# Feed-forward activation buffers moved 384 bytes up in SBUF

**Profiler page.** The page is one execution under the profiler, slowest core; times in us unless marked ns, Lnnn a source line. Parts: engine busy times, 40 slices in busy tenths (PEclk is TensorE's granted clock), DMA queues, the critical chain, the costliest instruction groups (busy, mean ns, idle before and its releaser), DMA issues.

```text
span 2302.2 us, 27398 instructions
## 1 busy us (share of the span) xinstructions
PE 2256.7 (98%) x10271; PEld 1858.0 (81%) x10271; DVE 1289.2 (56%) x1555; ACT 1054.8 (46%) x1356; POOL 40.9 (2%) x43
## 2 busy tenths in 40 slices
PE   6999999999999999999999998999999999999997
PEld 5788888888888888888878877888888888888886
DVE  3677755555555445545546564777555556545554
ACT  4464444444444334444445544444445554443443
POOL 0000000000000000000000120000000000000000
PEclk9999999999999999999999999999999999999999
DMA  6564466666566666656656654656655556666553
GB/s 203 160 177 131 125 203 184 188 187 191 186 189 189 186 191 192 189 186 191 187 165 202 187 154 161 189 175 196 191 176 169 166 167 186 194 193 210 184 192 101
DMA packets 283093, 413.89 MB, mean 180 GB/s; under 512 B 21309, under 2 KB 145993, under 8 KB 282473
## 3 DMA queue, kind: packets, MB, share of 16 engines
q1 hardware_dynamic: 280976, 406.32, 57.9%
q10 hardware_dynamic: 2010, 6.12, 0.8%
HBM read 410.28 MB, written 2.10 MB: 179 GB/s over the span
## 4 chain that ended last, share of the span: by engine, by line
PE 80%; issue 17%; DVE 1%; ACT 1%; DMA 0%; ACTq 0%; POOL 0%; POOLq 0%; DVEq 0%
PE acc L906 25%; PE acc L908 25%; PE acc L907 25%; PE tp L922 2%; PE mx L1030 1%; PE tp L1041 1%; PE mx L1057 1%; DVE w_lo L1173 0%; PE mx L986 0%; DMA vec_raw<-in_qk_conv_b 0%; ACT junk L568 0%; ACT xa_hi L560 0%; PE mx L1052 0%; DVE OUT L1677 0%; DVE xa_lo L1190 0%
## 5 line engine op out<-in xcount | busy, mean ns | idle before, releaser
L1173 DVE TENSOR_TENSOR w_lo<-raw,w_hi 128x1024 fp32r<-128x1024 f32 (+3 forms) x788 | 949.2, 1210 | 798.0 <-ACT w_hi L546 797.2
L546 ACT CAST w_hi<-raw 128x1024 fp32r<-128x1024 f32 (+3 forms) x788 | 805.2, 1027 | 922.7 <-PE acc L908 912.1
L906 PE MATMUL acc<-w_hi,xa_hi 128*128 128x512 f32 x2240 | 884.4, 395 | 4.2 <-DVE w_lo L1173 2.8
L908 PE MATMUL acc<-w_hi,xa_lo 128*128 128x512 f32 x2240 | 872.7, 390 | 0.0
L907 PE MATMUL acc<-w_lo,xa_hi 128*128 128x512 f32 x2240 | 872.0, 389 | 0.0
L906 PEld LDWEIGHTS acc<-w_hi,xa_hi 128*128 128x128 f32 x2240 | 420.9, 188 | 92.8 <-issue 4.1
L908 PEld LDWEIGHTS acc<-w_hi,xa_lo 128*128 128x128 f32 x2240 | 420.5, 188 | 88.6
L907 PEld LDWEIGHTS acc<-w_lo,xa_hi 128*128 128x128 f32 x2240 | 421.1, 188 | 85.2 <-issue 1.0
L906 PE MATMUL acc<-w_hi,xb_hi 128*128 128x512 f32 (+1 forms) x400 | 155.1, 388 | 4.3 <-DVE w_lo L1173 4.3
L908 PE MATMUL acc<-w_hi,xb_lo 128*128 128x512 f32 (+1 forms) x400 | 154.0, 385 | 0.0
L907 PE MATMUL acc<-w_lo,xb_hi 128*128 128x512 f32 (+1 forms) x400 | 153.9, 385 | 0.0
(11 more groups left out here) (211 smaller groups left out, 1095.4 us busy)
## 6 DMA issues: line engine op xcount, KB each, us to landing
raw<-in_w_in SPq DMA_DIRECT2D x192, 512.0 KB, 4.2
raw<-in_ffn_w_in SPq DMA_DIRECT2D x352, 256.0 KB, 2.9
raw<-in_gla_w_in SPq DMA_DIRECT2D x96, 512.0 KB, 3.8
raw<-in_ffn_w_out SPq DMA_DIRECT2D x88, 512.0 KB, 3.7
raw<-in_w_in SPq DMA_DIRECT2D x128, 256.0 KB, 3.0
raw<-in_gla_w_out SPq DMA_DIRECT2D x32, 512.0 KB, 4.2
raw<-in_ple_w_gate SPq DMA_DIRECT2D x32, 512.0 KB, 4.2
raw<-in_w_proj_mlstm SPq DMA_DIRECT2D x32, 512.0 KB, 3.9
```

What stands on the lines that cost most here:

```text
L546: nc.scalar.copy(w_hi[:, hl, 0:kc * job.w], raw[:, slot, 0:kc * job.w]).then_inc(hi_ready, 1)
L906: nc.tensor.matmul(a[t][:, 0:w], xh, hi, start=first, stop=False)
L908: ins = nc.tensor.matmul(a[t][:, 0:w], xl, hi, start=False, stop=last)
L1173: nc.vector.tensor_tensor(w_lo[:, hl, 0:kc * job.w], raw[:, slot, 0:kc * job.w], w_hi[:, hl, 0:kc * job.w].bitcast(F32), ALU.subtract) \
```

**Old kernel.**

| what | value |
|---|---|
| time, median of 3 runs (lowest, highest) | 2307.2 us (2304.74, 2307.3) |
| the profiled execution's own time | 2304.34 us |
| its span | 2302.2 us |
| TensorE matmuls busy | 2256.7 us, 98% |
| TensorE weight loads busy | 1858.0 us, 81% |
| VectorE busy | 1289.2 us, 56% |
| ScalarE busy | 1054.8 us, 46% |
| granted TensorE clock, mean | 0.997 of full speed |
| HBM, mean over the span | 179 GB/s read and written |
| matmul `acc<-w_hi,xa_hi` (x2240), least / median / most | 389 / 389 / 797 ns |
| weight load `acc<-w_hi,hid_hi` (x352), median | 188 ns |
| weight load `acc<-w_hi,yb_hi` (x64), median | 188 ns |

**Reference program.**

```python
D_FF = 5632          # ((8 * 2048 + 3 * 256 - 1) // (3 * 256)) * 256

def swiglu(hn, w_in, w_out):
    gate, up = jnp.split(jnp.einsum('btd,de->bte', hn, w_in), 2, axis=-1)
    return jnp.einsum('btf,fd->btd', jax.nn.silu(gate) * up, w_out)

h = h + swiglu(rmsnorm(h, ffn_norm[i]), ffn_w_in[i], ffn_w_out[i])
gate = jax.nn.sigmoid(jnp.einsum('btd,de->bte', rmsnorm(h, ple_norm[i]), ple_w_gate[i]))
h = h + gate * jnp.einsum('btk,kd->btd', p[i], ple_w_proj[i])
```

**Modification.** The buffers of the hidden units (`hid_hi`, `hid_lo`), those of the transposed `p` (`pT_hi`, `pT_lo`) and the broadcast norm weight `fn_bc` begin 384 bytes further up. Their offset now leaves the same remainder to 512 (`NC` is 512) as that of `w_hi`. Before, it was 128 bytes above that remainder; the buffers `xa`, `xb` are at the remainder of `w_hi`, and `yb`, which isn't moved, is 256 above it. No instruction is added or taken away.

```diff
-        w_hi, _ = own("w_hi", [P, HL_SLOTS, 2 * NC], F32R, HL_SLOTS * 4096)
+        w_hi, w_hi_at = own("w_hi", [P, HL_SLOTS, 2 * NC], F32R, HL_SLOTS * 4096)
...
-        o = phase
+        hid_at = phase + (w_hi_at - phase) % NC
+        o = hid_at
         hid_hi = at("hid_hi", [P, 24, T], F32R, o); o += 24576
         hid_lo = at("hid_lo", [P, 24, T], F32R, o); o += 24576
         assert o - ov <= room, (o - ov, room)
 
-        pT_hi = at("pT_hi", [P, 2, T], F32R, phase + 20 * 1024)
-        pT_lo = at("pT_lo", [P, 2, T], F32R, phase + 24576 + 20 * 1024)
+        pT_hi = at("pT_hi", [P, 2, T], F32R, hid_at + 20 * 1024)
+        pT_lo = at("pT_lo", [P, 2, T], F32R, hid_at + 24576 + 20 * 1024)
         p_tok = at("p_tok", [P, 2, T], F32, gates_at)
         PPJ = at("PPJ", [P, 2, D], F32, phase)
-        fn_bc = at("fn_bc", [P, D], F32, phase + 24576)
+        fn_bc = at("fn_bc", [P, D], F32, hid_at + 24576)
```

**Predicted.** TensorE was taken to bound the kernel where the change acts, so 1104 matmuls x 5.7 ns = 6.3 us all came off 2307.2 us, giving 2300.9 us, range 2298.0 to 2304.2.

**Effect.** New time over old: 0.9977, so close to no change.

The changed kernel took 2300.22 us (median of 17 runs, 2297.39 to 2303.42) where the kernel before took 2305.39 us (17 runs, 2302.61 to 2308.58): ratio 0.9977, 95% interval 0.9969 to 0.9984. It is 5.2 us faster, and the interval leaves out 1. The profiled execution took 2300.64 us with a span of 2298.5 us, 3.7 us less than the span of before.

A forecast was written before the change was run, and what follows sets the result against it.

The forecast's parts named there:

- Faster by over 0.2%: For the whole kernel's time, the outcome given chance 0.68, against 0.28 within 0.2% and 0.04 slower.
- Step 1: Hidden-buffer matmuls start every 232.4 ns, the pooled branch's every 226.7 ns; the 5.7 ns difference is the gain per matmul.
- Step 2: The p buffer's 3 x 16 matmuls also gain 5.7 ns each, counted among the 1104 concerned.
- Step 3: All 6.3 us lie on the path, since TensorE is last to finish around these stages and others have slack.
- Step 4: Hidden and p buffers, at the longer pace, begin 128 bytes above the rings' remainder to 512; the others at 0 or 256.
- The prediction's rival: The remainder isn't what slows hidden and p matmuls; pace stays 232.4 ns, time 2307 us; chance 0.28 for within 0.2%.
- Step 5: Weight loads take 188 ns in both groups, so the 5.7 ns loss lies where a load and a running matmul meet.

**Why the prediction came out right, and where its steps were off.**

"The rings" are the buffers `w_hi` and `w_lo`, from which TensorE reads the moving operand; "128 above the rings" means that a buffer's offset in SBUF, less that of `w_hi`, leaves 128 when divided by 512.

**The main cause.** The changed kernel took 2300.22 us against 2305.39, because the 1056 matmuls whose stationary operand is the hidden buffer start every 226.7 ns instead of every 232.4 ns. Their stages shrank from 470.7 to 464.9 us, 5.8 us, in a kernel where TensorE is busy for 98% of the span and ScalarE spends 909 of its 920 us of idle time ahead of its copies waiting for the matmuls. What sets the pace is the distance in SBUF between the stationary buffer and the rings. With the rings moved by 128 bytes, the hidden buffer left where it was and the other stationary buffers kept at their remainders to 512, the hidden buffer got the better pace (226.7 ns), while the matmuls on `xa` and the pooled branch's buffer fell to 232.4 ns and the kernel took 2341.49 us. With everything moved by 128 bytes together nothing changed (470.8 us).

**The forecast of the time.** A gain of 6.3 us was forecast, and 5.2 us were measured between the medians (3.7 to 7.1 us by the interval). That the forecast of 2300.9 us lies within 0.7 us of 2300.22 is partly luck: it started from 2307.2, the median of three runs, 1.8 us above the median of 17, and the gain was 1.1 us too large. "Faster by over 0.2%" came true narrowly, with 0.23%. At the same mean granted clock of 0.997 (rounded to three places), nine executions of the kernel before have a median of 2304.01 us and seven of the changed one 2297.79 us, 6.2 us apart.

**Step 1, the pace is read from two stages of the trace before: right.** 5.7 ns forecast, 232.4 - 226.7 = 5.7 ns measured, and 1056 x 5.7 ns = 6.0 us for the hidden buffer against 5.8 measured.

**Step 2, the p buffer's 48 matmuls bring 0.3 us: the pace is right, the gain doesn't show in the time.** At full clock their starts are nearer too: 11 distances took 2.56 us before and 2.49 us after. But the stage took 16.9 us before and 17.0 us after. TensorE waits 3.51 us in it for weights in both kernels, and the granted clock in the 10 us about that wait was 0.83 before and 0.86 after, with distances of about 0.43 us behind it. With the hidden and p buffers moved by only 128 bytes, which gives the same pace, the wait was 3.50 us, the clock stayed at 1.00 and the stage took 15.4 us (1188.3 to 1203.7 us). So the clock moves this stage by about 1.6 us between executions, five times the forecast term. How much of the 0.3 us reaches the end isn't shown.

**Step 3, all of it lies on the path: right for the stages, not for the end of the profiled execution.** 5.8 us were gained there and 3.7 us were left in the span. 0.5 us was already missing at the first hidden matmul (723.3 us, 722.8 before), as at the first matmul of the kernel (12.63 us, 12.16 before), under 0.1 in the p stage, and 1.5 us went behind it, where one stretch with 2.42 us of idle TensorE was granted a clock of 0.83 instead of 1.00 and six matmuls fewer started in it. The changed kernel's executions spread from 2297.4 to 2303.4 us, at mean clocks from 0.997 to 0.994. With the whole layout moved by 128 bytes, at the old pace, the same gap was also followed by a clock of 0.83, so the change isn't needed for it; whether it makes it more frequent isn't settled.

**Step 4, the buffers of the longer pace are 128 above the rings, the others 0 or 256: right as a reading, and the runs sharpen it.** The prediction's rival said that the remainder can't be the cause, since the pooled branch's buffer had the better pace at another one. The answer is that the remainder to 256 counts. With the hidden buffer 256 above the rings the kernel took 2300.67 us, the same as with equal remainders; with it 384 above, its stages took 470.8 us again; 192 above, 467.1 us. So "the same remainder to 512 as the weight rings" is enough but more than is needed.

**Step 5, the loss lies where a load and a running matmul meet: borne out in part.** That the distance between the loaded and the streamed buffer decides speaks for it; the load itself stays at a median of 188 ns in both kernels. If each load paid by itself, moving only the low part should have brought a third of the gain, 1.9 us; it brought none, 471.7 us. In that run the high and the low part also lay at another distance to each other than in any other, so how the loss is passed on between successive matmuls stays open.

ScalarE and VectorE write the same rings, so a clash of their writes with the reads of the hidden buffer would be another explanation. The traces speak against it. At the end of the hidden stages both engines, and GpSimd, stand still for more than 5 us, in the kernel before and in the changed one (window, its length, busy us and instructions of TensorE, its weight loads, VectorE, ScalarE and GpSimd, granted clock, DMA share, GB/s):

```profile
1188.64:1193.99 5.35, 5.35 (x25) 4.33 (x24) 0.00 (x0) 0.00 (x0) 0.00 (x0) 1.00 0.42 119
```

```profile
1183.47:1188.68 5.21, 5.21 (x24) 4.32 (x23) 0.00 (x0) 0.00 (x0) 0.00 (x0) 1.00 0.45 139
```

(TensorE's counts take in matmuls that only reach into the window.) Each window reaches from the start of one matmul to that of the 23rd after it, so the distances are 5.35 / 23 = 232.6 ns before and 5.21 / 23 = 226.5 ns after: the loss is there in full when neither engine writes. The transfers of weights do go on, but they write `raw`, and when only the rings were moved `raw` and the hidden buffer stayed where they were, and the pace changed all the same.

The Trainium skill, "TensorE: Matmul & The Clock Gate", section "Step-by-step: what each phase is for", says that TensorE reads the two operands through independent ports and that "Loading the next tile's weights doesn't steal SBUF read bandwidth from the running matmul." Here the distance between the two operands changes the pace from 226.7 to 232.4 ns and back, also while no engine writes the rings, so the measurement speaks against taking the two reads as wholly independent. By the same page, section "Back-to-back issue gap", 512 columns at the higher clock are 512/2.4 + 2.5 = 216 ns apart, an estimate for a single isolated matmul. The same section of the Trainium skill gives about 131 ns for a sustained stream of loads and matmuls of this width. Here the better pace, 226.7 ns, is above both, and no run here shows why.

**What to carry to other kernels.**

Where TensorE streams one buffer while it loads tiles from another, compare the distance between starts from stage to stage at the same shape and clock. If one stage is a few ns longer per matmul with no wait in it, look at the distance of its stationary buffer from the buffer that is streamed: in this kernel a multiple of 256 bytes was good, 128 bytes off it cost 2.5% of the pace (232.4 ns for 226.7), and padding of 128 bytes mended it. Give the high and the low part both a good distance (with the low part alone at one, the stages took 471.7 us and nothing was gained), and don't let small tensors of odd sizes ahead of the shared area decide this by chance: with the rings moved by 128 bytes this kernel took 36 us more.

**What the runs showed of the hardware that was not expected.**

- The pace of fp32r matmuls of 128 x 512 depends on the distance of the two operands' buffers, at an unchanged granted clock of 1.00: 226.7 ns at 0 and 256 bytes, 228.8 ns at 192, 232.3 to 232.5 ns at 128 and 384 (remainders to 512). It is so with ScalarE and VectorE standing still as well: 232.6 ns before, 226.5 ns after.
- The place of a buffer by itself has no such effect: 128 bytes more for everything left both paces as they were.
- With one of the two stationary buffers at a good distance and the other at a bad one, no matmul is the better for it: 233.3 ns.
- The same idle gap of 2.4 us was followed by a lower granted clock in one execution (0.83 over 10 us) and not in another (1.00), worth six matmuls or 1.4 us.
